# Attention of one core in batches of four key blocks: rotary score products on 64 rows, exponentials over two banks, another division of the PSUM banks

### What does this kernel compute?

```python
D_MODEL, BATCH, SEQ, DEPTH = 1024, 8, 2048, 2
CHUNK, N_HEADS, QK_NOPE, QK_ROPE, V_HEAD = 64, 8, 128, 64, 128
Q_LORA, KV_LORA, D_FF = 384, 256, 2816
...
def shared_kv(h, kv_in_norm, w_dkv, kv_latent_norm, w_kr, w_uk, w_uv, positions):
    # computed once from the stream after the last self-path layer; shared by every MLA layer
    b, s, _ = h.shape
    hn = rms_norm(h, kv_in_norm)
    c_kv = rms_norm(hn @ w_dkv, kv_latent_norm)            # (B,S,KV_LORA)
    k_rope = rope(hn @ w_kr, positions)                     # (B,S,QK_ROPE), shared over heads
    k_nope = (c_kv @ w_uk).reshape(b, s, N_HEADS, QK_NOPE)  # (B,S,H,QK_NOPE)
    v = (c_kv @ w_uv).reshape(b, s, N_HEADS, V_HEAD)        # (B,S,H,V_HEAD)
    return k_nope, k_rope, v

def mla_attention(h, w_dq, q_latent_norm, w_uq, w_o, k_nope, k_rope, v, positions):
    b, s, _ = h.shape
    c_q = rms_norm(h @ w_dq, q_latent_norm)                              # (B,S,Q_LORA)
    q = (c_q @ w_uq).reshape(b, s, N_HEADS, QK_NOPE + QK_ROPE)
    q_nope = q[..., :QK_NOPE]
    q_rope = rope(q[..., QK_NOPE:], positions)
    scale = (QK_NOPE + QK_ROPE) ** -0.5
    nb = s // Q_BLOCK
    qn_blocks = q_nope.reshape(b, nb, Q_BLOCK, N_HEADS, QK_NOPE).transpose(1, 0, 2, 3, 4)
    qr_blocks = q_rope.reshape(b, nb, Q_BLOCK, N_HEADS, QK_ROPE).transpose(1, 0, 2, 3, 4)
    key_chunk = jnp.arange(s) // CHUNK

    def attend_block(args):
        qn, qr, blk = args  # (B,Q_BLOCK,H,*)
        sc = (jnp.einsum('bqhd,bkhd->bhqk', qn, k_nope)
              + jnp.einsum('bqhr,bkr->bhqk', qr, k_rope)).astype(jnp.float32) * scale
        q_chunk = (blk * Q_BLOCK + jnp.arange(Q_BLOCK)) // CHUNK
        mask = key_chunk[None, :] <= q_chunk[:, None]          # block-causal chunk mask
        sc = jnp.where(mask[None, None], sc, NEG_INF)
        p = jax.nn.softmax(sc, axis=-1).astype(v.dtype)
        return jnp.einsum('bhqk,bkhd->bqhd', p, v)             # (B,Q_BLOCK,H,V_HEAD)

    o = lax.map(attend_block, (qn_blocks, qr_blocks, jnp.arange(nb)))  # (nb,B,Q_BLOCK,H,V)
    o = o.transpose(1, 0, 2, 3, 4).reshape(b, s, N_HEADS * V_HEAD)
    return o @ w_o

def reference(x, positions, attn_norm, ffn_norm, final_norm, sc_w_in, sc_conv_w, sc_w_out,
              kv_in_norm, w_dkv, kv_latent_norm, w_kr, w_uk, w_uv,
              w_dq, q_latent_norm, w_uq, w_o,
              ffn_w_up, ffn_conv_w, ffn_conv_b, ffn_w_down):
    h = x
    kv = None
    for layer in range(DEPTH):
        hn = rms_norm(h, attn_norm[layer])
        if layer < N_A:
            h = h + short_conv_mixer(hn, sc_w_in[layer], sc_conv_w[layer], sc_w_out[layer])
        else:
            i = layer - N_A
            k_nope, k_rope, v = kv
            h = h + mla_attention(hn, w_dq[i], q_latent_norm[i], w_uq[i], w_o[i],
                                  k_nope, k_rope, v, positions)
        h = h + conv_ffn(rms_norm(h, ffn_norm[layer]), ffn_w_up[layer], ffn_conv_w[layer],
                         ffn_conv_b[layer], ffn_w_down[layer])
        if layer == N_A - 1:
            kv = shared_kv(h, kv_in_norm, w_dkv, kv_latent_norm, w_kr, w_uk, w_uv, positions)
    return rms_norm(h, final_norm)
```

### What was edited?

The two score products and the value products of a block were issued block by block. Now four key blocks form a batch: four plain products into four banks, then the four rotary products, of which each uses 64 rows, alternately the lower and the upper half of the partitions. Both operands stand in both halves for that: the shared rotary key is now stored twice, and the rotary queries of the pair are copied crosswise by DMA to a second place (`other`), since a head's queries are by nature in one half only. Scores of the next batch are issued ahead of the value products of the current one. Score banks become four, output banks two, and projections keep two. Off the diagonal one exponential covers two neighbouring banks. The store for exponentials grows from three to eight full blocks, the flat outputs move to another place, and the projections for the second query tile of head 0 move ahead of the first scores.

```diff
--- before.py
+++ after.py
@@ -118,7 +118,7 @@
 
     steps = []
     bk = Banks()
-    for name, ids in (("mb", range(6)), ("nb", (6, 7)), ("s", (0, 1, 2)), ("o", (3, 4, 5)), ("m7", (6, 7))):
+    for name, ids in (("mb", range(6)), ("nb", (6, 7)), ("s", range(4)), ("o", (4, 5)), ("m7", (6, 7))):
         bk.ring(name, ids)
     ring = {"main": "mb"}
 
@@ -132,8 +132,9 @@
                 bk.take("mb", st)
             elif kind in ("qx", "qn", "kn", "qp", "vh"):
                 bk.take(ring["main"], st)
-            elif kind == "score":
-                bk.take("s", st)
+            elif kind == "scores":
+                for r in range(4):
+                    bk.take("s", ("score", st[1], st[2], 4 * st[3] + r))
             elif kind == "pv" and st[3] == 0:
                 bk.take("o", ("o",) + st[1:3] + (0,))
                 bk.take("o", ("o",) + st[1:3] + (1,))
@@ -304,42 +305,49 @@
     for i, p in enumerate(first_pieces(0)):
         put(p)
         fill(lat, i)
-    put(*lat[5])
+    put(("other", 0, 0), *lat[5])
     put(("blank", 1))
     first = {}
-    for tt, slots in ((1, (0, 0, 1, 1, 4)), (2, (6, 7, 13, 8, 15)), (3, (17, 18, 25, 20, 27))):
+    ring["main"] = "m7"
+    put(("qx", 0, 1), ("qn", 0, 1), ("qp", 0, 1), ("other", 0, 1))
+    for tt, slots in ((1, (4, 4, 1, 4, 3)), (2, (4, 5, 9, 6, 11)), (3, (13, 14, 21, 15, 23))):
         for i, p in zip(slots, first_pieces(tt)):
-            first.setdefault(i, []).append(p)
-    first[28] = [("wa", "uq", 2), ("wa", "qr", 2)]
-    blocks = [(hd, qt, kb) for hd in range(NHEAD) for qt in range(NTT) for kb in range(4 * qt + 4)]
-    ring["main"] = "m7"
-    look = 2
+            if tt > 1 or p[0] in ("kn", "vh"):
+                first.setdefault(i, []).append(p)
+            if tt > 1 and p[0] == "qp":
+                first[i].append(("other", 0, tt))
+    first[24] = [("wa", "uq", 2), ("wa", "qr", 2)]
+    batches = [(hd, qt, b) for hd in range(NHEAD) for qt in range(NTT) for b in range(qt + 1)]
     pieces = []
-    for j in range(look):
-        put(("score",) + blocks[j])
-    for i, (hd, qt, kb) in enumerate(blocks):
-        if qt == 0 and kb == 0:
-            put(*pieces)
+    put(("scores",) + batches[0])
+    for n, (hd, qt, b) in enumerate(batches):
+        if qt == 0:
             pieces = head_pieces(hd + 1) if hd + 1 < NHEAD else []
-            start, n_pieces = i if hd else 9, len(pieces)
+            start, n_pieces = 4 * n + (0 if hd else 18), len(pieces)
             if hd == NHEAD - 1:
                 put(*[("wo", oc) for oc in range(8)])
                 put(*[("wup", 1, j) for j in range(3)])
-        if i + look < len(blocks):
-            if blocks[i + look][0] != hd:
+        if n + 1 < len(batches):
+            if batches[n + 1][0] != hd:
                 put(*pieces)
                 pieces = []
-            put(("score",) + blocks[i + look])
-        if hd == 0:
-            put(*first.get(i, ()))
-        if pieces and (i - start) * n_pieces >= (n_pieces - len(pieces)) * (37 if hd else 28):
-            put(pieces.pop(0))
-        put(("pv", hd, qt, kb))
-        if kb == 4 * qt + 1:
-            put(("even", hd, qt, 0))
-        elif kb == 4 * qt + 3:
-            put(("even", hd, qt, 1))
-            put(("turn", hd, qt))
+            put(("scores",) + batches[n + 1])
+            if hd % 2 and hd + 1 < NHEAD and batches[n + 1] == (hd, 2, 0):
+                put(("other", (hd + 1) // 2, 0), ("other", (hd + 1) // 2, 1))
+        for kb in range(4 * b, 4 * b + 4):
+            i = 4 * n + kb % 4
+            if hd == 0:
+                put(*first.get(i, ()))
+            while pieces and (i - start) * n_pieces >= (n_pieces - len(pieces)) * (34 if hd else 17):
+                put(pieces.pop(0))
+            put(("pv", hd, qt, kb))
+            if kb == 4 * qt + 1:
+                put(("even", hd, qt, 0))
+            elif kb == 4 * qt + 3:
+                put(("even", hd, qt, 1))
+                put(("turn", hd, qt))
+                if hd % 2 and hd + 1 < NHEAD and qt == 3:
+                    put(("other", (hd + 1) // 2, 2), ("other", (hd + 1) // 2, 3))
 
     proj_stage("w_o", "n3")
     ffn(1, False, opened(("n3", 3)))
@@ -402,7 +410,8 @@
         sq = Mem("sq", 4 * K)
         rsb = Mem("rs", 2 * K)
         hal = Mem("hal", 64)
-        banks = [stack.enter_context(nc.psum_tensor("ps%d" % i, [128, TT], F32)) for i in range(8)]
+        psum = stack.enter_context(nc.psum_tensor("ps", [128, 8 * TT], F32))
+        banks = [psum[:, i * TT:(i + 1) * TT] for i in range(8)]
 
         def signal(name):
             sig = Signal(stack.enter_context(nc.semaphore(name)), None if known is None else known[name])
@@ -426,7 +435,7 @@
         wqr_in = [signal("wqr_in_%d" % i) for i in range(2)]
         sin_moved = [signal("sin_moved_%d" % t) for t in range(NTT)]
         cos_moved = [signal("cos_moved_%d" % t) for t in range(NTT)]
-        kr_moved = signal("kr_moved")
+        other_in = [signal("other_in_%d" % t) for t in range(NTT)]
         wo_in = [signal("wo_in_%d" % i) for i in range(8)]
         turned = [signal("turned_%d" % i) for i in range(NTT)]
         out_done = signal("out_done")
@@ -500,9 +509,19 @@
         def qrope(pair, lo, n):
             return B.at((pair % 2) * HSLOT + 8 * K + 32 * VW + 2 * lo, n)
 
-        def krope(hd, lo, n):
-
-            return W1.at(2 * lo, n) if hd % 2 else W2.at(8 * K + 2 * lo, n)
+        def krope(lo, n, p0):
+
+            return W2.at(8 * K + 2 * lo, n, BF16, p0, p0 + 64)
+
+        def other(lo, n, p0):
+
+            return W1.at(2 * lo, n, BF16, p0, p0 + 64)
+
+        def qrope_half(hd, lo, n, p0):
+
+            if (hd % 2) * 64 != p0:
+                return other(lo, n, p0)
+            return B.at(((hd // 2) % 2) * HSLOT + 8 * K + 32 * VW + 2 * lo, n, BF16, p0, p0 + 64)
 
         def ckv(c, tt):
             return Dg.at((c * 4 + tt) * K, TT)
@@ -531,10 +550,10 @@
 
         def flat_out(hd, qt, qb=0, n=4):
 
-            return E.at((8, 9, 14, 15)[qt] * K + qb * 256, n * 128)
-
-        def pt(i):
-            return E.at(i * K, TT)
+            return sq.at(qt * K + qb * 256, n * 128)
+
+        def pt(i, n=1):
+            return E.at((0, 1, 2, 3, 4, 5, 14, 15, 6, 7, 8, 9)[i] * K, n * TT)
 
 
         def nsrc(nm, c, n=1):
@@ -573,7 +592,7 @@
         p_slot, p_before, p_last, n_full = {}, {}, {}, 0
         for st in exp_no:
             d = st[3] - 4 * st[2]
-            p_slot[st] = n_full % 3 if d < 0 else 3 + d
+            p_slot[st] = n_full % 8 if d < 0 else 8 + d
             n_full += d < 0
             p_before[st] = p_last.get(p_slot[st])
             p_last[p_slot[st]] = st
@@ -704,22 +723,25 @@
                             ins = q.matmul(bank(st, b4 * 128, b4 * 128 + 128), ckv(k, tt)[:, b4 * 128:b4 * 128 + 128],
                                            wuvv[:, k, hd * 128:(hd + 1) * 128], start=(k == 0), stop=(k == 1))
                     ins.then_inc(*pe_done.up(st))
-                elif kind == "score":
-                    _, hd, qt, kb = st
-                    c0 = max(0, 128 * (kb - 4 * qt))
-                    pe.wait_ge(*dve_done.at(("read", ("kn", hd, kb // 4))))
+                elif kind == "scores":
+                    _, hd, qt, b = st
+                    some = [("score", hd, qt, kb) for kb in range(4 * b, 4 * b + 4)]
+                    first_col = [128 * r if b == qt else 0 for r in range(4)]
+                    pe.wait_ge(*dve_done.at(("read", ("kn", hd, b))))
+                    pe.wait_ge(*dve_done.at(("read", ("qn", hd, qt))))
+                    for r, c0 in enumerate(first_col):
+                        bank_free(some[r])
+                        q.matmul(bank(some[r], c0), HB(hd, 1, (4 * b + r) * 128, 128), HB(hd, 0, qt * TT + c0, TT - c0),
+                                 start=True, stop=False)
                     if hd == 0:
-                        pe.wait_ge(*dve_done.at(("read", ("krj", kb // 4))))
-                    elif hd == 1:
-                        pe.wait_ge(*pool_done.at("zero odd kr"))
-                        pe.wait_ge(*kr_moved.at("kr"))
-                    pe.wait_ge(*dve_done.at(("read", ("qn", hd, qt))))
+                        pe.wait_ge(*dve_done.at(("read", ("krj", b))))
                     pe.wait_ge(*dve_done.at(("read", ("qp", hd // 2, qt))))
-                    bank_free(st)
-                    q.matmul(bank(st, c0), HB(hd, 1, kb * 128, 128), HB(hd, 0, qt * TT + c0, TT - c0),
-                             start=True, stop=False)
-                    q.matmul(bank(st, c0), krope(hd, kb * 128, 128), qrope(hd // 2, qt * TT + c0, TT - c0),
-                             start=False, stop=True).then_inc(*pe_done.up(st))
+                    pe.wait_ge(*other_in[qt].at((hd // 2, 1)))
+                    for r, c0 in enumerate(first_col):
+                        p0 = 64 * (r % 2)
+                        q.matmul(bank(some[r], c0), krope((4 * b + r) * 128, 128, p0),
```

(39 more changed lines are left out.)

### Where does the old version spend its time?

One profiled execution on the slowest core, in us unless ns is written; L12 is line 12 of the kernel. 1 busy time (PEld: TensorE's weight loads), 2 busy tenths in 40 slices (PEclk: granted clock), 3 DMA queues, 4 the chain that ended last, 5 costly groups with the idle time before them and its releaser, 6 DMA issues.

```text
span 1594.8 us, 23606 instructions; the slowest of 8 cores (1586.8 to 1594.8 us)
## 1 busy us (share of the span) xinstructions
PE 1537.3 (96%) x8088; PEld 734.7 (46%) x8088; DVE 1097.3 (69%) x1875; ACT 565.3 (35%) x1013; POOL 86.4 (5%) x117
## 2 busy tenths in 40 slices
PE   5899999999999999999999999999999999999996
PEld 1344444334444444444356666644444444444442
DVE  2686656787778997776576555336777777777777
ACT  2211124322222222244646666743332222222243
POOL 0000000030300000000000000100000000000000
PEclk9999999999999999999999999999999999999998
DMA  9721312321312131201111111431321213131105
GB/s 183 167 39 22 60 40 42 51 73 27 53 21 47 40 60 27 40 1 29 42 19 27 20 21 21 65 56 21 60 39 19 50 27 54 27 53 27 28 1 211
DMA packets 47460, 76.10 MB, mean 48 GB/s; under 512 B 19504, under 2 KB 21296, under 8 KB 46320
## 3 DMA queue, kind: packets, MB, share of 16 engines
q0 software_dynamic: 25600, 47.45, 18.5%
q1 hardware_dynamic: 21744, 27.14, 5.8%
HBM read 107.61 MB, written 8.39 MB: 73 GB/s over the span
## 4 chain that ended last, share of the span: by engine, by line
PE 90%; DVE 4%; DMA 3%; issue 2%; ACT 1%; DVEq 0%; SPq 0%; ACTq 0%; POOLq 0%
PE ps L635 34%; PE ps L650 19%; PE ps L609 10%; PE ps L626 7%; PE ps L719 4%; PE ps L737 4%; PE ps L721 4%; PE ps L665 3%; PE ps L598 2%; PE ps L686 2%; DMA sb_W<-w_in 2%; DMA sb_h<-xT 1%; PE ps L704 1%; PE ps L694 1%; DVE sb_B L930 1%
## 5 line engine op out<-in xcount | busy, mean ns | idle before, releaser
L635 PE MATMUL ps<-sb_A,sb_W 128*128 128x512 bf16 x2816 | 635.6, 380 | 5.4 <-DVE sb_A L866 3.3
L635 PEld LDWEIGHTS ps<-sb_A,sb_W 128*128 128x128 bf16 x2816 | 274.4, 98 | 344.7 <-issue 19.6
L650 PE MATMUL ps<-sb_B,sb_W 128*128 128x512 bf16 x1408 | 330.1, 379 | 3.7 <-DVE sb_B L930 3.7
L848 DVE TENSOR_TENSOR sb_h<-ps,sb_h 128x512 f32<-128x512 f32 x384 | 258.7, 687 | 69.3 <-PE ps L626 49.0
L790 ACT ACTIVATE sb_E<-sb_E,sb_cst 128x512 f32<-128x512 f32 x176 | 127.0, 722 | 421.4 <-DVE sb_E L922 421.4
L650 PEld LDWEIGHTS ps<-sb_B,sb_W 128*128 128x128 bf16 x1408 | 137.5, 98 | 170.7 <-issue 5.5
L916 DVE TENSOR_SCALAR sb_E<-sb_Dg,sb_cst 128x512 f32<-128x512 f32 x176 | 86.4, 491 | 155.3 <-ACT sb_Dg L786 155.0
L609 PE MATMUL ps<-sb_A,sb_W 128*128 128x512 bf16 x768 | 173.4, 388 | 12.5 <-DMA sb_W<-w_in 6.6
L786 ACT COPY sb_Dg<-ps 128x512 f32<-128x512 f32 x176 | 102.2, 581 | 174.3 <-PE ps L635 174.1
L922 DVE SCALAR_TENSOR_TENSOR sb_E<-sb_Dg,sb_cst,sb_E 128x512 f32<-128x512 f32 x176 | 132.8, 754 | 19.1 <-DVE sb_E L919 0.9
L919 DVE SCALAR_TENSOR_TENSOR sb_E<-sb_Dg,sb_cst,sb_E 128x512 f32<-128x512 f32 x176 | 132.5, 753 | 18.8 <-DVE sb_E L916 0.5
(11 more groups left out here) (91 smaller groups left out, 1026.3 us busy)
## 6 DMA issues: line engine op xcount, KB each, us to landing
sb_W<-w_up POOLq DMA_DIRECT2D x44, 512.0 KB, 5.3
sb_W<-w_down POOLq DMA_DIRECT2D x10, 1024.0 KB, 10.3
sb_W<-w_in POOLq DMA_DIRECT2D x8, 768.0 KB, 9.4
sb_h<-xT SPq DMA_DIRECT2D x3, 2048.0 KB, 11.3
outT<-sb_h SPq DMA_DIRECT2D x3, 2048.0 KB, 7.5
sb_h<-xT SPq DMA_DIRECT2D x4, 512.0 KB, 9.7
sb_W<-w_out POOLq DMA_DIRECT2D x1, 2048.0 KB, 16.6
sb_W<-w_o POOLq DMA_DIRECT2D x8, 256.0 KB, 10.0
```

Of the source, the lines that this page charges most:

```text
L635: ins = q.matmul(bank(st), wv[:, k, half, :], As(k, tt), start=(k == 0), stop=(k == 7))
L650: ins = q.matmul(bank(st), dn_slot(gi)[:, j - GROUPS[gi][0], oc * 128:(oc + 1) * 128], ab(j, tt), start=((gi, j) == todo[0]), stop=((gi, j ...
L848: q.tensor_tensor(out=H(oc, tt), in0=bank(product), in1=H(oc, tt), op=ALU.add).then_inc(*dve_done.up(("read", product)))
```

### How long did it take before?

| what | value |
|---|---|
| time, median (us) | 1595.2 |
| profiled execution, its own time (us) | 1596.29 |
| profiled execution, span of its slowest core (us) | 1594.8 |
| spans of the 8 cores (us) | 1586.8 to 1594.8 |
| mean granted TensorE clock of the 8 cores | 0.990 to 0.994 |
| TensorE busy (us, share of the span) | 1537.3, 96% |
| VectorE busy | 1097.3, 69% |
| ScalarE busy | 565.3, 35% |
| first and last reciprocal of the attention's outputs, L1015 (us from the start) | 800.9, 1045.8 |
| granted clock in each stretch shown from 840 to 1120 us | 1.00 |

### Did it help?

New time over old: 1.0133, so slower.

The changed kernel takes 1617.0 us against 1595.2 us: 1.0133 of the time before, 95% interval 1.012 to 1.0146, so it is 21.8 us slower. The profiled execution took 1616.09 us, the span of its slowest core is 1614.5 us.

What follows compares the result with a forecast made beforehand. Attention was taken as TensorE-bound before, ScalarE close behind; after the change ScalarE's chain paces heads. Head 0 gains some 3 us, heads 1 to 6 nothing, the last loses about 5; sum given as +5 us, 1600 us, range 1574 to 1620.

Steps and rivals of the forecast that it cites:

- What the rotary products saved: Attention: 64-row rotary products running two side by side save 3.4 us a head, 28 us in all.
- The step that failed: Heads 1 to 6: about 30.5 us a head by ScalarE, near the 31 us of before, so no gain.
- The chain through ScalarE: Between batches: next scores wait until exponentials have read their banks, leaving ScalarE idle 0.6 to 1.0 us a batch.
- about 5 us was forecast: Last head, without projections between its blocks: loses about 5 us.
- 3.1 us was forecast: Diagonal batch: costs ScalarE 1.5 + 4 x 0.21 + 0.7 = 3.1 us, against 2.2 us of TensorE.
- The start: Head 0, richer in projections, gains some 3 us; moving the halves by DMA adds little.
- The sign: Whole kernel: slower, by 5 us; chance of within 2% 0.86, of slower by over 2% 0.09.
- halves that do not overlap: Rotary products: if the two 64-row halves do not run side by side, about 1617 us; no separate chance given.

### Why the kernel became slower, and where the prediction was right and wrong

**The main cause is that TensorE waits for PSUM banks, 25.9 us more than before.** The change gives a third output bank away for a fourth score bank, and it issues scores four blocks at a time. The division of the banks alone, put into the kernel before, took 1614.8 to 1618.2 us, against 1617.0 us for the whole change and about 1595 to 1596 us before: TensorE then waits 24.5 us, instead of 0.6 us, at the first value products of the query tiles until VectorE has emptied the output banks. In the changed kernel the score products of four blocks stand ahead of those places and these waits are 9.0 us, but four blocks on four banks must wait for exponentials of the batch just issued: 17.7 us, instead of 0.2, ahead of the plain score products. So it is in part chance that the division alone costs as much as the whole change.

Each kind was also reduced by itself. With a projection of the next head put ahead of the tiles' first value products in heads 1 to 6, the first kind fell from 9.0 to 3.4 us, the second stayed, and the kernel took 1611.6 us, in a single run, instead of 1617.0 us. With 128-row rotary products, batches of two key blocks removed the second kind (14.0 us to none) and took 1611.4 us against 1619.9 us with batches of four, while the first kind grew from 7.8 to 12.4 us. No run gave the changed kernel a third output bank back.

**What the rotary products saved was sized rightly; a price was left out.** The prediction had 28 us in all from pairs of 64-row products. In the trace they run side by side, 127 of 160 pairs starting within 6 ns, and save 26.9 us; with all of them on the same 64 rows the kernel took 1634.4 to 1638.1 us instead of 1617. The Trainium skill, "TensorE: Matmul & The Clock Gate", section "The mechanism", says the same of products on different row groups: they overlap and start some 4 ns apart. What the prediction did not have is the passage from 128-row to 64-row products and back, about 0.095 us each way; the weights of the new height were not loaded there while the other height ran. On 154 passages in the trace that is 14.8 us. Net of it and of the 2.4 us wait for the crosswise copy the form should save 9.7 us; with 128-row products in its place the kernel took 1619.9 us, so 3 us or less came out. Most of the rest is taken up by longer waits for banks, 4.9 us, and at the start, 2.3 us.

**The step that failed: that ScalarE sets the pace of heads 1 to 6, about 30.5 us each, so that they neither gain nor lose.** They lost 1.7 us each (30.5 to 32.2 us). ScalarE does not set that pace: halving its exponentials off the diagonal took 31 us of work out of these six heads and returned 1.8 us. The trace has the loss on TensorE: per head, passages took 1.9 us, output banks 1.3 us and score banks 1.8 us, against 3.5 us saved by the pairs (sums over six heads of 11.2, 8.1, 10.7 and 20.9 us), which leaves 1.5 us of the 1.7. The prediction had looked at the four score banks only; that two output banks stood in the same line of the diff and what empties them was not followed.

**The chain through ScalarE was right in kind, for the last head.** The prediction had a batch's scores wait until the exponentials of the batch before have read their banks, and ScalarE then idle 0.6 to 1.0 us until the scores are there. ScalarE did stand idle 0.9 to 1.2 us between batches in head 7. That head has no projections to fill the waits and grew by 3.5 us, where about 5 us was forecast. There ScalarE does set the pace: with 5.1 us of its exponentials left out the head took 4.2 us less. The timeline of ScalarE in head 7 of the changed kernel:

```profile
1050.82 1.94 ACT L844 ACTIVATE sb_E<-ps 128x1024 bf16<-128x1024 f32 x2 [1.21 <-PE ps L742]
1053.64 0.54 ACT L850 ACTIVATE sb_E<-ps 128x448 bf16<-128x448 f32 x1 [0.89 <-PE ps L742]
1054.08 0.20 ACT L851 ACTIVATE sb_E<-ps 64x64 bf16<-64x64 f32 x1
1054.18 0.42 ACT L850 ACTIVATE sb_E<-ps 128x320 bf16<-128x320 f32 x1
1054.50 0.22 ACT L851 ACTIVATE sb_E<-ps 64x64 bf16<-64x64 f32 x1
1054.61 0.33 ACT L850 ACTIVATE sb_E<-ps 128x192 bf16<-128x192 f32 x1
1054.82 0.23 ACT L851 ACTIVATE sb_E<-ps 64x64 bf16<-64x64 f32 x1
1054.92 0.23 ACT L850 ACTIVATE sb_E<-ps 128x64 bf16<-128x64 f32 x1
1055.03 0.24 ACT L851 ACTIVATE sb_E<-ps 64x64 bf16<-64x64 f32 x1
1056.26 1.94 ACT L844 ACTIVATE sb_E<-ps 128x1024 bf16<-128x1024 f32 x2 [0.99 <-PE ps L742]
```

Here a diagonal batch begins at 1053.64 and the next at 1056.26, 2.62 us, where 3.1 us was forecast. Its eight exponentials take 1.63 us from first start to last end, not the 2.41 us that their times add up to, because each starts about 0.1 us before the one ahead has ended. The forecast had added up the means of such rows.

**The start was mis-sized.** The prediction had head 0 gain some 3 us and the copies add little. Head 0 ended 8.4 us later: the queries of the second tile now come ahead of the first scores, where VectorE is behind (one wait of 5.3 us there), and one crosswise copy was waited for, 2.2 us. No run tested this part by itself.

Sum: the forecast was 5 us slower, 1600 us, within 1574 to 1620 us; it became 21.8 us slower. Its terms, 3 us gained in head 0, nothing in heads 1 to 6 and 5 us lost in head 7, make 2 us and not 5 us, unless the copies at the start were meant to add the rest. The sign was right. That the range held, by 3 us, is luck, since three prices were left out of the sum: the passages (14.8 us), the output banks (8.4 us more than before) and most of the start. It is chance, too, that the time came out at the 1617 us that the prediction gave for halves that do not overlap: they do. What is left open is how much of the bank waits each part costs, as smaller batches lengthened the waits for output banks.

### What carries over to other kernels?

When PSUM banks are divided anew, follow each ring to the engine that empties it: a bank taken from an output ring costs as much as its engine needs, behind its queue, at the place where the next tile begins, and one bank was worth some 20 us here in the order of before (ratio 1.0126). Count what stands between the last reader of a bank and its next writer in program order; a batch as large as its ring makes the writer wait for the batch just issued. A saving by products of another height is to be charged for each passage to that height and back, so it pays by the length of the run between passages.

### What did the runs show of the hardware?

Two 64-row products on different halves of the rows, into different banks, take the time of one; 127 of 160 such pairs start within 6 ns. Where the first pair of a diagonal batch has 512 columns in one half and 384 in the other, the next product of the shorter half, last of the four in program order, starts 50 ns ahead of the third. Passing between 128-row and 64-row products costs about 0.095 us each way; the weight load, 0.09 to 0.11 us, is not made ahead there, which would account for it, but no run varied that alone.

ScalarE's instructions overlap: behind each other, exponentials of 1,024, 448 and 64 columns start 0.92, 0.44 and 0.10 us apart while their records last 1.02, 0.54 and 0.20 to 0.24 us. Means from the groups must not be added up for a chain. The Trainium skill, "ScalarE: Activation LUTs", section "What ACT_TABLE_LOAD costs", states such an overlap, about 93 ns for activations behind each other; the records here agree, with 0.10 us.
